# GpSimd instead of VectorE forms the gated input of a recurrence, in two instructions, with weight requests between them

## The diff under test

The VectorE instruction that forms `ICs` goes. GpSimd gets a loop over the 64 tiles: it adds 1 to `thi` in place, waits for its own result, and multiplies by `Ct` into `ICs`. After each tile it asks for the next recurrence weights where a condition on the tile number holds; before, it asked for all of them in a loop that only waited for their slots. The requests for the gate weights and the rest of GpSimd's program stand behind the new loop.

```diff
-                t = step - 3
-                if 0 <= t < 4 * NU:
-                    hf, j = UNITS[t // 4][1], t % 4
-                    sl = slice(512 * j, 512 * j + 512)
-                    dve.wait_ge(s_ti, t + 1)
-                    if t >= 8:
-                        dve.wait_ge(s_mm, t - 7)
-                    dve.scalar_tensor_tensor(out=ICs[hf][:, sl], in0=thi[t % 2][:], scalar=1.0, in1=Ct[t % 3][:], op0=ALU.add,
-                                             op1=ALU.mult).then_inc(s_ic, 1)
...
             pool.dma_start(out=BDR, in_=bd_d[0]).then_inc(d_bd, 16)
             pool.dma_start(out=BDI, in_=bd_d[1]).then_inc(d_bd, 16)
+            for t in range(4 * NU):
+                hf, j = UNITS[t // 4][1], t % 4
+                sl = slice(512 * j, 512 * j + 512)
+                pool.wait_ge(s_ti, t + 1)
+                pool.tensor_scalar(out=thi[t % 2][:], in0=thi[t % 2][:], scalar1=1.0, scalar2=None, op0=ALU.add).then_inc(s_i1, 1)
+                pool.wait_ge(s_i1, t + 1)
+                if t >= 8:
+                    pool.wait_ge(s_mm, t - 7)
+                pool.tensor_tensor(out=ICs[hf][:, sl], in0=thi[t % 2][:], in1=Ct[t % 3][:], op=ALU.mult).then_inc(s_ic, 1)
+                while nextw < 56 and (nextw < NW + 40 or t >= (8 * (WORDER[nextw - NW] - 40) + 7 if WORDER[nextw - NW] < 48
+                                                              else 8 * (WORDER[nextw - NW] - 48) + 12)):
+                    load_w(nextw)
+                    nextw += 1
             for k in range(nextw, 56):
                 load_w(k)
             pool.wait_ge(s_lp, 60)
```

More of the change, by code:

```diff
@@ L278, in build @@
         s_ic = sem("s_ic")
+        s_i1 = sem("s_i1")
         s_mm = sem("s_mm")
```

## The program it belongs to

```python
def rg_lru(x, w_r, b_r, w_i, b_i, lam):      # x: output of the width-4 convolution
    ...
    r = jax.nn.sigmoid(einsum(xb, w_r) + b_r)
    i = jax.nn.sigmoid(einsum(xb, w_i) + b_i)
    log_a = -LRU_C * r * jax.nn.softplus(-lam)
    a = jnp.exp(log_a)
    mult = jnp.sqrt(jnp.maximum(-jnp.expm1(2.0 * log_a), 0.0))
    u = mult * (i * x)
    # h_t = a_t h_(t-1) + u_t, by an associative scan over the positions
```

## Baseline

| | |
|---|---|
| time, median of 3 runs | 1290.96 us (1290.59 to 1293.17) |
| the profiled execution's own time | 1295.37 us |
| span of its slowest core (core 0) | 1293.6 us |
| spans of the 8 cores | 1272.6 to 1293.6 us |
| mean granted TensorE clock, 8 cores | 0.939 to 0.945 |
| TensorE busy | 1085.3 us (84%) |
| VectorE busy | 819.2 us (63%) |
| ScalarE busy | 555.2 us (43%) |
| GpSimd busy | 328.3 us (25%) |

### Profiler output for the unedited kernel

One profiled execution on the slowest core, in us unless ns is written; L12 is line 12 of the kernel. 1 busy time (PEld: TensorE's weight loads), 2 busy tenths in 40 slices (PEclk: granted clock), 3 DMA queues, 4 the chain that ended last, 5 costly groups with the idle time before them and its releaser, 6 DMA issues.

```text
span 1293.6 us, 23848 instructions; the slowest of 8 cores (1272.6 to 1293.6 us)
## 1 busy us (share of the span) xinstructions
PE 1085.3 (84%) x7672; PEld 560.7 (43%) x7672; DVE 819.2 (63%) x1126; ACT 555.2 (43%) x716; POOL 328.3 (25%) x435
## 2 busy tenths in 40 slices
PE   3677987899879997899488888888886799999981
PEld 1254653575454753575333333333332344444430
DVE  0334457746576457746747898889888235666676
ACT  2223433244315443244238788887978121111100
POOL 3235444446436454446300000000021100000001
PEclk9878998999979998999589999999999899999996
DMA  9983121212122121212010100100048900111121
GB/s 144 194 153 86 40 50 31 55 47 59 32 44 67 37 52 33 57 45 52 1 33 9 18 17 1 17 17 10 1 54 133 221 1 33 65 66 66 66 88 75
DMA packets 50536, 73.38 MB, mean 57 GB/s; under 512 B 7024, under 2 KB 31856, under 8 KB 50416
## 3 DMA queue, kind: packets, MB, share of 16 engines
q0 software_dynamic: 22000, 33.10, 17.0%
q1 hardware_dynamic: 28416, 38.76, 9.1%
HBM read 81.21 MB, written 8.39 MB: 69 GB/s over the span
## 4 chain that ended last, share of the span: by engine, by line
PE 58%; DVE 14%; issue 9%; DMA 8%; ACT 6%; POOL 3%; SPq 1%; DVEq 1%; POOLq 0%; ACTq 0%
PE pA L430 20%; PE pA L522 5%; DMA s_arena<-s_arena 4%; DVE s_arena L815 3%; PE pX L430 3%; PE pT L522 3%; PE pT L430 3%; PE pY L650 2%; PE pB L430 2%; PE pSS L650 2%; PE pA L589 2%; PE pB L522 2%; DMA s_arena<-wlp 2%; PE pB L613 1%; PE pT L613 1%
## 5 line engine op out<-in xcount | busy, mean ns | idle before, releaser
L430 PE MATMUL pA<-s_XT,s_wbf 128*128 128x512 bf16 x928 | 240.7, 408 | 69.9 <-DVE s_arena L798 49.0
L1046 POOL TENSOR_TENSOR s_arena<-s_arena 128x512 f32<-128x512 bf16 x120 | 138.9, 1161 | 160.5 <-DMA s_arena<-s_arena 150.3
L430 PEld LDWEIGHTS pA<-s_XT,s_wbf 128*128 128x128 bf16 x928 | 92.1, 103 | 199.9 <-issue 113.9
L430 PE MATMUL pA<-s_XT 128*128 128x512 bf16 x512 | 119.2, 387 | 5.8 <-ACT s_arena L753 5.8
L687 ACT ACTIVATE s_arena<-pSS 128x1024 bf16<-128x1024 f32 x96 | 99.4, 1036 | 52.3 <-PE pSS L472 51.9
L1054 POOL TENSOR_SCALAR_AFFINE_SELECT s_arena<-s_arena 128x512 bf16<-128x512 bf16 x96 | 62.2, 648 | 187.9 <-ACT s_arena L687 187.4
L762 ACT ACTIVATE s_wbf<-pA,s_cst 128x512 f32<-128x512 f32 x32 | 22.0, 687 | 166.7 <-PE pA L430 166.7
L1025 POOL DMA_DIRECT2D s_wbf<-win x56 | 31.6, 565 | 238.8 <-PE pX L430 237.7
L708 ACT ACTIVATE s_arena<-pA,s_cst 128x512 bf16<-128x512 f32 x60 | 41.2, 687 | 105.8 <-PE pA L430 105.8
L905 DVE TENSOR_TENSOR_SCAN s_arena<-s_arena 128x512 f32<-128x512 f32 x64 | 81.7, 1276 | 7.6 <-DVE s_arena L897 1.4
L430 PEld LDWEIGHTS pA<-s_XT 128*128 128x128 bf16 x512 | 50.9, 100 | 69.4 <-issue 11.4
(11 more groups left out here) (149 smaller groups left out, 2066.1 us busy)
## 6 DMA issues: line engine op xcount, KB each, us to landing
s_arena<-s_arena SPq DMA_DIRECT2D x232, 64.0 KB, 2.0
s_wbf<-win POOLq DMA_DIRECT2D x56, 256.0 KB, 4.2
s_XT<-xT POOLq DMA_DIRECT2D x8, 1024.0 KB, 45.1
s_arena<-xres SPq DMA_DIRECT2D x16, 512.0 KB, 3.2
y<-s_arena SPq DMA_DIRECT2D x16, 512.0 KB, 2.6
s_arena<-tab SPq DMA_DIRECT2D x16, 256.0 KB, 7.9
s_XT<-win POOLq DMA_DIRECT2D x16, 256.0 KB, 15.0
s_arena<-wlp POOLq DMA_DIRECT2D x8, 256.0 KB, 14.8
```

Source lines behind the costliest of these rows:

```text
L430: ins = pe.matmul(dst, lhsT=w[:, 128 * kc:128 * kc + 128], rhs=mov(kc), start=(kc == 0), stop=(kc == 7))
L1046: pool.tensor_tensor(out=t2[i % NT2][:, 0:cols], in0=ks[i % NKS][:, 0:cols], in1=tabs[1 if half == "m" else 3][:, c0:c0 + cols], op=ALU.mu ...
```

## On the chip

Change in run time: +3.5%.

The changed kernel takes 1337.26 us (median; 1332.82 to 1339.63) against 1292.07 us for the kernel before (1290.59 to 1293.33) on the same chip: ratio 1.0347, 95% interval 1.0315 to 1.0380, so 45 us slower. In some executions the cores of one die show a lower granted clock (0.79 instead of 0.94 in one of them) and the whole takes some 7% longer; the times and ranges in this document leave those out. The profiled execution's slowest core is core 1, its span 1334.1 us.

The account below looks back on a forecast made before the run. In the recurrence no engine alone was taken as the limit; weight traffic between it and the merge was the second place that matters. Sum: 1291 - 12 + 28 = 1307 us, range 1291 to 1320 us with 8 chances in 10.

Parts of the forecast that it names:

- 28 for late weight transfers: Before the merge: gate weights, asked for behind the last gated input, delay WAP, WLP and the first product by about 28 us.
- about 34 us later: End of the recurrence: gate-weight requests, before from 955.9 us, now follow the last gated input, begun at 987.5 us on VectorE.
- 29 us ahead of `WAP`: GpSimd's queue before the merge: 4.2 MB of gate weights at 142 GB/s need about 29 us, ahead of WAP and WLP.
- 12 us saved: Recurrence: VectorE loses 0.67 us per tile, 43 us over 64 tiles, but is on the chain only in part of the steps.
- the longer path to the gated input free: Recurrence: GpSimd's 2.3 us per tile fits a step of about 5.2 us, and the scan reads the tile four steps later.
- GpSimd: 2.3 us per tile: Recurrence: estimated GpSimd work per tile, its multiply at 1.17 us plus the add.
- the step of about 5.2 us: Recurrence: length of one step, into which GpSimd's estimated 2.3 us per tile was said to fit.
- The strongest way to not slower: Whole kernel: VectorE chain gives back 20 us, late transfers at a higher rate cost only 14 us, giving 1285 us.

## Looking back

### Why the direction was right and the size was not

The forecast was 1307 us (1291 to 1320), as 1291 less 12 for the recurrence plus 28 for late weight transfers. Measured were 1337 us, 45 us above the kernel before. The profiled executions (means of eight cores) split the 45 us: 6.7 us in the recurrence, from the first convolution output to the last scan, and 38.4 us between the last scan and the first merge product with `WLP`. So both terms were off, by 19 and by 10 us. The direction came out because the larger term was seen; the smaller one had the wrong sign.

- **Main cause: the place of the gate-weight requests. Named rightly, sized too small.** In GpSimd's in-order program the 16 requests stood behind the last gated input; they were made at 994.7 instead of 955.9 us, and the weights of the merge, `WAP` and `WLP`, queued behind them. With that delay alone put into the old kernel (one added wait, VectorE keeping its work) the time was 1330 us, 38 us more. With the requests moved back into the loop of the changed kernel it fell from 1337 to 1307 us.
- **Why 38 and not 28 us.** The forecast put the requests about 34 us later, at 990 us, and gave the gate weights 29 us ahead of `WAP`, once asked for at 988.2 us. These parts add up to about 31 us; for the 28 of its sum it gives no reason. On core 0 the first product moved from 1015.4 to 1053.4 us. The requests began at 994.7 us, 6.5 us after `WAP`'s old request, because GpSimd has 3.3 us of work per tile and the last tiles, without projections, come about as fast: its last two adds start 4.5 and 3.3 us after the ones before them. From the first request to the product it took 58.7 us, where `WAP` and `WLP` alone had taken 27.2 us: 31.5 us more. The sum is 38.0 us. The forecast had left out the merge's row loads (3.7 MB on SyncE's queue), which now fell into the middle of the wait. While both queues had work, from 1015 to 1035 us, GpSimd's queue moved 86 GB/s instead of 162 after them. By these rates I estimate 9 us lost on the way to the product, where the old kernel, whose row loads began 7 us before `WLP` had landed, lost about 2 (0.75 MB in those 7 us, 1.07 MB in 7 us before them). The Trainium skill, page "DMA: Bandwidth & Descriptors", section "Queues, rings and completion order", says that a DMA engine takes turns between the queues that have work for it; the trace agrees, 53.5% of the engines' time for one queue and 52.2% for the other, but no run took the row loads away. The clock of the idle TensorE adds nothing: the first eight products with `WLP` took 3.57 us at half the clock (1.2 GHz) against 1.89 us for eight at 2.4 GHz, but they had taken 3.57 us before the change too, and from there to the end the two kernels take 278.1 and 277.1 us (means of eight cores).
- **The step that failed: "12 us saved" in the recurrence.** It took 6.7 us more, 352.9 instead of 346.2 us. The forecast counted VectorE's relief, held the longer path to the gated input free, and put GpSimd's effect on the VectorE instructions beside it at nothing, without a reason. With GpSimd merely filling buffers, three fills per tile, the recurrence took 327.9 us, 18.3 less than before. With five fills, on a path about as long as the real one (3.5 against 3.7 us from the tanh to the gated input), it took 334.1 us, 12.1 less. That this equals the forecast's 12 is luck: it is 18 for the relief less 6 for a path that the forecast held free. With the add and the product in place of the five fills, so with GpSimd reading SBUF, the recurrence took 352.2 us: the reads cost 18 us. VectorE's `Ms` product (square root times gated input, both in SBUF) went from 684 to 994 ns and the scan from 1276 to 1340 ns, while the instruction that reads PSUM kept its length (745 and 726 ns). With the same kind of GpSimd work on an unused buffer in the old kernel, nobody waiting for it, the recurrence rose from 346 to 380 us. The Trainium skill, page "SBUF — State Buffer", section "Who interferes with whom", has the rule: a VectorE instruction with two SBUF inputs contends with a GpSimd instruction that reads SBUF, and not with one that only writes. The runs agree with both halves: 994 ns under reads, 685 ns under fills.
- **"GpSimd: 2.3 us per tile".** It was 1.83 + 0.2 + 1.29, about 3.3 us: the add was guessed and came out longer than the product. This still fits the step of about 5.2 us that the forecast named, and from 660 to 960 us VectorE waited directly for GpSimd for 1.1 us. The conclusion that a longer path is free was only nearly right: going from three fills (1.9 us) to five (3.3 us) cost 6 us.
- **"The strongest way to not slower"** had 20 us from VectorE and late transfers at 14 us. The transfers cost 38; the risk lay on the other side, and the range had no room for a second loss.

### What to carry to other kernels

Arithmetic given to an engine that also issues transfers moves every request that stands behind it in its program: look up what that engine asked for in that stretch and when, and put those requests between the new instructions. Before moving a VectorE instruction to GpSimd, count the VectorE instructions with two SBUF inputs that will run beside it; here they took back 18 us, more than the 12 us that the move had freed. When a load that ended a wait is pushed back, count its queue in series from the first request, and look up what other queues will move meanwhile: here they halved its rate.

### What the runs showed of the hardware that was not expected

- On GpSimd, adding a scalar to a 128x512 f32 tile in place took longer than its product with a bf16 tile: 1.49 us for the commonest adds, 1.15 us for the shortest products. The means, 1.83 and 1.29 us, also hold time in which VectorE was ahead (the add of 2.49 us behind a scan).
- Who starts first decides who is held: the `Ms` product took 1.65 us when it began inside GpSimd's product, and GpSimd's add 2.49 us when it began just behind a scan.
- GpSimd fills of 128x512 f32 took 0.53 us beside busy VectorE code, and left its two-input instructions alone (685 and 1275 ns). They did not leave everything alone: VectorE's small product with a scalar, one SBUF input, 128x128 bf16, went from 247 to 428 ns beside three fills per tile (399 ns in the changed kernel). The kernel before, then three fills, 600 to 960 us:

```profile
L934 DVE TENSOR_SCALAR s_arena<-s_CB,s_cst 128x128 bf16<-128x128 bf16 x32 | 5.9, 247 | 0.2 <-DVE s_AG L820 0.2
...
L926 DVE TENSOR_SCALAR s_arena<-s_CB,s_cst 128x128 bf16<-128x128 bf16 x32 | 7.1, 428 | 0.2 <-DVE s_AG L821 0.2
```
